# Expert weights used unrounded, in four 32-column strips, instead of in two rounded parts

## What was changed

The rounded parts, their splits and the ring of four are gone. The chunks lie unrounded in a ring of 18 slots, and a slot is free again once TensorE has used its chunk. The operands are plain fp32. The 96 tokens form three groups of 32, and the output of a product stands in four strips of 32 PSUM partitions: strips 0 to 2 hold the three groups for columns 0 to 767, 256 at a time, and strip 3 holds the last 256 columns of group 0, then 1, then 2. Inputs and hidden rows are transposed by VectorE in 32x32 blocks instead of by TensorE. Three experts form one pass of the loop.

```diff
+Q = 32
+WIDE = 256
+MOE_N = 3 * WIDE
+MATS = "guy"
+RING = 18
+STEPS = 3
+LOOPS = EXPERTS // STEPS - 1
+STREAM = 12 * EXPERTS
...
-        wt = put("wt", [P, 6, 4096], 0)
+        wt = put("wt", [P, RING, 2048], 0)
...
-        w_parts = [put(f"w_parts{k}", [P, 2, 2048], kb, F32R) for k, kb in enumerate((96, 112, 128, 160))]
...
-        m_xt = [put(f"m_xt{k}", [P, DT, P], 176 + 4 * k, F32R) for k in range(2)]
-        m_hidt = [put(f"m_hidt{k}", [P, DT, P], 184 + 4 * k, F32R) for k in range(2)]
+        m_y2 = put("m_y2", [CAP, D], 170)
+        m_xt = [put(f"m_xt{k}", [P, DT, CAP], 176 + 3 * k) for k in range(STEPS)]
+        m_hidt = [put(f"m_hidt{k}", [P, DT, CAP], 160 + 3 * k) for k in range(STEPS)]
...
+                def load(n, q=0):
+                    mat, k, e = chunk_of_stream(n)
+                    w = {"g": exp_w_gate, "u": exp_w_up, "y": exp_w_down}[mat]
+                    s = n % RING
+                    sp.dma_start(wt[:, s, :].rearrange("p (t f) -> p t f", t=2),
+                                 block_of(w[l, at(e, STEPS, q)], 2 * k, 2, 0, D)).then_inc(slot_full[s], 16)
...
+                for n in range(14, RING):
+                    load(n)
+                with sp.Fori(0, LOOPS) as q:
+                    for n in range(RING, RING + 12 * STEPS):
+                        chunk_used(sp, l, n - RING, q)
+                        load(n, q)
+                for n in range(RING + 12 * STEPS * LOOPS, STREAM):
+                    chunk_used(sp, l, n - RING)
+                    load(n)
...
-                chunk(f"ple{l}", 0, srcs[0])
-                chunk(f"ple{l}", 1, srcs[1])
+                for c in range(2):
+                    chunk_used(sp, l, STREAM - STREAM % RING + c)
+                    chunk(f"ple{l}", c, srcs[c])
...
-                def product_of_parts(phase, key, lhs, i, between=None):
-                    both = [fill(pe, f"{phase}{l}", f"{key}{f}", i) for f in range(2)]
+                def strips(phase, j, mat, lhs, q=0, between=None):
+                    (low, low_full), (high, high_full) = [fill(pe, f"{phase}{l}", (mat, j, half), q) for half in range(2)]
                     for k in range(4):
-                        c = 4 * MOE_USES.index(key) + k
-                        pe.wait_ge(moe_wl[l], chunk_count(phase, c, i))
-                        w = w_parts[c % RING][:, :, :].rearrange("p k (j f) -> p k j f", f=D)
-                        for f, (b, full) in enumerate(both):
-                            for j in range(2):
-                                for x, part in ((0, 0), (1, 0), (0, 1)):
-                                    last = nc.tensor.matmul(b[:, :], lhs[x][:, 2 * k + j, :],
-                                                            w[:, part, j, f * HALF:(f + 1) * HALF],
-                                                            start=(k == j == 0 and x == part == 0),
-                                                            stop=(k == 3 and j == 1 and part == 1))
-                            if k == 3:
-                                last.then_inc(full, 1)
-                        if k < 3:
-                            last.then_inc(moe_wused[l], 1)
+                        n = stream_chunk(phase, j, mat, k)
+                        pe.wait_ge(slot_full[n % RING], at(slot_loads(l, n), 32 if phase == "moe" else 0, q))
+                        w = wt[:, n % RING, :].rearrange("p (t f) -> p t f", t=2)
+                        for t in range(2):
+                            kt = 2 * k + t
+                            for r in range(3):
+                                out = low[:, r * WIDE:(r + 1) * WIDE] if r < 2 else high[:, 0:WIDE]
+                                for strip in range(4):
+                                    g, first = (strip, r * WIDE) if strip < 3 else (r, MOE_N)
+                                    last = nc.tensor.matmul(out[strip * Q:(strip + 1) * Q, :],
+                                                            lhs[:, kt, g * Q:(g + 1) * Q],
+                                                            w[:, t, first:first + WIDE],
+                                                            start=(kt == 0 and r != 1), stop=(kt == DT - 1 and r != 0))
+                                if kt == DT - 1 and r == 1:
+                                    last.then_inc(low_full, 1)
+                        last.then_inc(moe_wused[l] if k < 3 else high_full, 1)
                         if k == 1 and between is not None:
                             between()
...
+                def step(phase, j, n, q=0):
+                    columns_ready_of(n + 1, q)
+                    for mat in "gu":
+                        strips(phase, j, mat, m_xt[(j + 1) % STEPS], q)
+                    hidden_ready(n + 1, q)
+                    strips(phase, j, "y", m_hidt[j], q)
...
+                with pe.Fori(0, LOOPS) as q:
+                    for j in range(STEPS):
+                        step("moe", j, j, q)
+                for j in range(STEPS):
+                    step("end", j, STEPS * LOOPS + j)
+                hidden_ready(EXPERTS)
+                strips("down", 0, "y", m_hidt[0], 0, lambda: embedding_inputs(l))
...
-                def splits(phase, i, *cs):
-                    for c in cs:
-                        dve.wait_ge(moe_wh[l], chunk_count(phase, c, i))
-                        k = LAST_DOWN[c] if phase == "down" else c % 12
-                        v.tensor_tensor(w_parts[c % RING][:, 1, :], wt[:, k // 2, k % 2 * 2048:k % 2 * 2048 + 2048],
-                                        w_parts[c % RING][:, 0, :].bitcast(F32), ALU.subtract).then_inc(moe_wl[l], 1)
...
+                def input_columns(j, n, q=0):
+                    dve.wait_ge(moe_rows[l], at(16 * (n + 1), 0 if isinstance(q, int) else 16 * STEPS, q))
+                    for b in range(4):
+                        for g in range(CAP // Q):
+                            last = v.transpose(m_xt[j][b * Q:(b + 1) * Q, :, g * Q:(g + 1) * Q],
+                                               m_x[g * Q:(g + 1) * Q, :]
+                                               .rearrange("p (k q i) -> p k q i", q=4, i=Q)[:, :, b, :])
+                    last.then_inc(moe_xt_set[l], 1)
+                def hidden(phase, j, to, q=0):
+                    written = {"first": 0, "moe": j + 1, "end": STEPS * LOOPS + j + 1}[phase]
+                    if written:
+                        dve.wait_ge(moe_hidt_set[l], at(written, STEPS if phase == "moe" else 0, q))
+                    for half in range(2):
+                        cols = slice(2 * WIDE * half, 2 * WIDE + WIDE * half)
+                        drained(dve, f"{phase}{l}", ("g", j, half), q)
+                        b, done = filled(dve, f"{phase}{l}", ("u", j, half), q)
+                        v.tensor_tensor(m_hid[:, cols], m_silu[:, cols], b[:, 0:cols.stop - cols.start], ALU.mult)\
+                            .then_inc(done, 1)
+                    for half in range(2):
+                        drained(dve, f"{phase}{l}", ("u", j, half), q)
+                    for b in range(4):
+                        for g in range(CAP // Q):
+                            v.transpose(m_hidt[to][b * Q:(b + 1) * Q, 0:6, g * Q:(g + 1) * Q],
+                                        m_hid[g * Q:(g + 1) * Q, :]
+                                        .rearrange("p (k q i) -> p k q i", q=4, i=Q)[:, :, b, :])
+                    for b in range(4):
+                        for g in range(CAP // Q):
+                            last = v.transpose(m_hidt[to][b * Q:(b + 1) * Q, 6:8, g * Q:(g + 1) * Q],
+                                               m_hid[CAP:P, g * WIDE:(g + 1) * WIDE]
+                                               .rearrange("p (k q i) -> p k q i", q=4, i=Q)[:, :, b, :])
+                    last.then_inc(moe_hidt_set[l], 1)
...
```

More of the change, by code:

```diff
@@ L118, in leave, with stream_chunk, chunk_of_stream, used_count @@
         self.local, self.i, self.per = 0, 0, 0
[L121 to L133, removed]
+def stream_chunk(phase, j, mat, k):
+    m = {"first": -2, "moe": 3 * j, "end": 3 * (STEPS * LOOPS + j), "down": 3 * (EXPERTS - 1) - 2}[phase]
+    return 4 * (2 + m + MATS.index(mat)) + k
+def chunk_of_stream(n):
+    if n < 8:
+        return MATS[n // 4], n % 4, 0
+    if n >= STREAM - 4:
+        return "y", n % 4, EXPERTS - 1
+    i, c = (n - 8) // 12, (n - 8) % 12
+    return MATS[c // 4], c % 4, i + (c < 8)
+def used_count(n):
+    return 3 * (n // 4) + n % 4 + 1 if n % 4 < 3 else 3 * (n // 4 + 1) + 1
+def slot_loads(l, n):
+    earlier = sum(k % RING == n % RING for k in range(STREAM))
+    return 16 * (l * earlier + n // RING + 1)
 def psum_keys(keys):
@@ L418, in build, with moe_keys @@
         bank = [ctx.enter_context(nc.psum_tensor(f"bank{b}", [P, HALF], F32)) for b in range(8)]
-        psum, slot = Plan(8), Plan(12)
-        moe_gu = [("g0", 0), ("u0", 1), ("g1", 2), ("u1", 3)]
```

(231 more changed lines are left out.)

119 lines of the change are left out of this document (21 added, 98 removed).

## The computation

```python
def expert_choice_moe(h, router_w, w_gate, w_up, w_down):
    ...
    aff = jax.nn.softmax((xt @ router_w).astype(F32), axis=-1)
    gates, idx = lax.top_k(aff.T, cap)
    xe = xt[idx]
    hid = jax.nn.silu(jnp.einsum('ecd,edf->ecf', xe, w_gate)) * jnp.einsum('ecd,edf->ecf', xe, w_up)
    ye = jnp.einsum('ecf,efd->ecd', hid, w_down) * gates[..., None].astype(h.dtype)
    y = jnp.zeros((n_tok, D), h.dtype).at[idx.reshape(-1)].add(ye.reshape(-1, D))
    return y.reshape(B, S, D)

def trunk(...):
    for i in range(DEPTH):
        ...
        h = h + expert_choice_moe(rms_norm(h, ffn_norm[i]), router_w[i], exp_w_gate[i], exp_w_up[i], exp_w_down[i])
        h = h + per_layer_embedding(h, p[i], ple_norm[i], ple_w_up[i], ple_w_gate[i])
    return rms_norm(h, final_norm)
```

## Baseline

| what | value |
|---|---|
| median of three timed runs | 2402.29 us (2400.91 to 2403.64) |
| span of the profiled execution | 2401.1 us |
| TensorE matmul busy | 2350.0 us, 98% of the span |
| VectorE busy | 1772.0 us, 74% |
| ScalarE busy | 1361.9 us, 57% |
| chain that ended last, share of TensorE | 93%, of it 44% in the mixture's products (L1716) |
| splitting of the mixture's weights | VectorE 874.3 us (L2318), ScalarE 734.0 us (L1245) |

### Its profile

One profiled execution on the slowest core, in us unless ns is written; L12 is line 12 of the kernel. 1 busy time (PEld: TensorE's weight loads), 2 busy tenths in 40 slices (PEclk: granted clock), 3 DMA queues, 4 the chain that ended last, 5 costly groups with the idle time before them and its releaser, 6 DMA issues.

```text
span 2401.1 us, 34575 instructions
## 1 busy us (share of the span) xinstructions
PE 2350.0 (98%) x12246; PEld 1960.3 (82%) x12246; DVE 1772.0 (74%) x2021; ACT 1361.9 (57%) x1495; POOL 295.8 (12%) x353
## 2 busy tenths in 40 slices
PE   9999999999989999999999999999999999999997
PEld 8888888888778888888878888887788888888886
DVE  7565566465779888888865677666688888888864
ACT  5233233232457777777774455444267777777762
POOL 1000000000111112111121101000111211121111
PEclk9999999999999999999999999999999999999999
DMA  7323333222589999999972533332699999999941
GB/s 253 123 92 128 110 110 128 73 91 92 202 330 394 394 390 389 396 394 389 393 222 56 140 96 103 89 101 80 215 366 389 390 394 394 389 388 396 353 143 44
DMA packets 209775, 577.41 MB, mean 240 GB/s; under 512 B 23185, under 2 KB 64657, under 8 KB 209553
## 3 DMA queue, kind: packets, MB, share of 16 engines
q1 hardware_dynamic: 195056, 530.55, 59.3%
q0 software_dynamic: 14624, 45.63, 7.6%
HBM read 547.82 MB, written 30.43 MB: 241 GB/s over the span
## 4 chain that ended last, share of the span: by engine, by line
PE 93%; DVE 3%; DMA 1%; ACT 1%; issue 1%; SPq 0%; POOL 0%; DVEq 0%; POOLq 0%; ACTq 0%
PE bank L1716 44%; PE bank L1566 41%; PE bank L1489 4%; PE bank L1910 1%; PE bank L1892 1%; DVE d_parts L655 1%; DMA m_x<-rows_normed,idx_t 1%; PE bank L1496 0%; DMA raw<-in_ret_w_in 0%; ACT d_parts L646 0%; ACT xt L1107 0%; PE bank L1603 0%; DVE n_b L2462 0%; PE bank L1932 0%; DMA rows_summed<-m_y,idx_out 0%
## 5 line engine op out<-in xcount | busy, mean ns | idle before, releaser
L2318 DVE TENSOR_TENSOR w_parts<-wt,w_parts 128x2048 fp32r<-128x2048 f32 x384 | 874.3, 2289 | 132.0 <-ACT w_parts L1245 125.2
L1245 ACT CAST w_parts<-wt 128x2048 fp32r<-128x2048 f32 x384 | 734.0, 1913 | 190.8 <-PE bank L1716 182.5
L1716 PE MATMUL bank<-w_parts,m_xt 128*128 128x512 f32 x2976 | 689.5, 390 | 2.1 <-ACT m_y L1303 2.1
L1716 PEld LDWEIGHTS bank<-w_parts,m_xt 128*128 128x128 f32 x2976 | 556.0, 188 | 117.7 <-issue 2.9
L1716 PE MATMUL bank<-w_parts,m_hidt 128*128 128x512 f32 x1632 | 382.8, 393 | 3.0 <-DVE m_hidt L2310 3.0
L1566 PE MATMUL bank<-d_parts,xt 128*128 128x512 f32 (+1 forms) x1872 | 382.0, 360 | 1.9 <-DVE d_parts L655 1.8
L1716 PEld LDWEIGHTS bank<-w_parts,m_hidt 128*128 128x128 f32 x1632 | 305.7, 189 | 66.5 <-issue 3.3
L1566 PEld LDWEIGHTS bank<-d_parts,xt 128*128 128x128 f32 x1872 | 313.1, 189 | 54.8 <-issue 3.0
L655 DVE TENSOR_TENSOR d_parts<-raw,d_parts 128x512 fp32r<-128x512 f32 (+1 forms) x168 | 215.5, 1295 | 107.2 <-ACT d_parts L646 106.2
L646 ACT CAST d_parts<-raw 128x512 fp32r<-128x512 f32 (+1 forms) x168 | 183.4, 1107 | 195.7 <-PE bank L1566 185.3
L1566 PE MATMUL bank<-xt,d_parts 128*128 128x512 f32 (+1 forms) x1488 | 278.2, 342 | 5.4 <-DVE d_parts L655 3.1
(11 more groups left out here) (202 smaller groups left out, 2154.3 us busy)
## 6 DMA issues: line engine op xcount, KB each, us to landing
wt<-in_exp_w_gate SPq DMA_DIRECT2D x128, 1024.0 KB, 13.6
wt<-in_exp_w_up SPq DMA_DIRECT2D x128, 1024.0 KB, 14.5
wt<-in_exp_w_down SPq DMA_DIRECT2D x128, 1024.0 KB, 13.4
raw<-in_ret_w_in SPq DMA_DIRECT2D x32, 1024.0 KB, 5.1
raw<-in_na_w_in SPq DMA_DIRECT2D x24, 1024.0 KB, 5.2
raw<-in_ret_w_in SPq DMA_DIRECT2D x32, 512.0 KB, 4.6
raw<-in_ret_w_out SPq DMA_DIRECT2D x16, 1024.0 KB, 5.3
raw<-in_ple_w_gate SPq DMA_DIRECT2D x8, 1024.0 KB, 7.6
```

Of the source, the lines that this page charges most:

```text
L1245: nc.scalar.copy(w_parts[c % RING][:, 0, :], wt[:, place // 2, place % 2 * 2048:place % 2 * 2048 + 2048])\
L1716: last = nc.tensor.matmul(b[:, :], lhs[x][:, 2 * k + j, :], w[:, part, j, f * HALF:(f + 1) * HALF], start=(k == j == 0 and x == part == 0) ...
L2318: v.tensor_tensor(w_parts[c % RING][:, 1, :], wt[:, k // 2, k % 2 * 2048:k % 2 * 2048 + 2048], w_parts[c % RING][:, 0, :].bitcast(F32), AL ...
```

## Expected

Gapless TensorE and full DMA engines were taken to bound the mixture almost equally. Per mixture 24 us plus some 4 us, less about 4 us for later embedding weights, were summed to 48 us; forecast 2352 us, range 2325 to 2382 us.

## On the chip

The edit cost 1.0% of the run time.

The kernel became slower: 2426.99 us median of 4 runs (2424.52 to 2429.74) against 2402.48 us (2400.91 to 2403.64), a ratio of 1.0101 with a 95% interval of 1.0089 to 1.0113. The forecast was 2352 us. The profiled execution spans 2424.7 us.

What follows compares the result with a forecast made beforehand.

Steps and rivals of the forecast that it cites:

- Its own terms: Over both mixtures: 24 us each at the end, some 4 us each for earlier loads, less about 4 us for later embedding weights; 48 us.
- four strips run at once: In the mixture's products: 72 x 0.443 = 31.9 us of TensorE for an expert, an estimate, below the present 34.12 us.
- The one way to slower that was named: In the mixture, only two strips run at once: 64 us an expert, near 3350 us; slower by over 0.2% overall had 0.19.
- transfers then set the pace: In the mixture, every byte of weights must still come: 13.4 MB at 392 GB/s, about 34 us an expert.
- TensorE should finish a few us after the last chunk lands: At each mixture's end, 18 slots and nothing between load and product: finish near 1213 us instead of 1237, 24 us counted.
- the first loads did come earlier: In each mixture, earlier loads were to gain some 4 us.
- the lag of 25 us between last landing and last product: At the mixture's end: last load issued by 1206 us, TensorE ending at 1237 us; removing this lag was the gain.

## Afterwards

### Why the prediction was wrong

The main cause of the slower time is an order on ScalarE. The changed program rounds the first chunk of the embedding's weights before it scales the output rows of expert 14 (of 0 to 15). That chunk is queued behind all expert weights and lands at 1231 us; the down product of expert 15, which needs the PSUM banks of those rows, stood for 14.7 us in the first mixture and 13.5 us in the second. With these two items swapped and nothing else, the two waits shrank from 28.2 us to 5.2 us together, and the kernel took 2403.51 us instead of 2426.99 us, while the kernel before took 2402.1 us. So 23.5 of the 24.5 us lost come from there. The forecast of 2352 us was 75 us off: by this loss, and by a gain of some 50 us that did not come. (Its own terms add up to 48 us, which gives 2354 us.)

Point by point:

- That four strips run at once, at an estimated 31.9 us of TensorE for an expert: right. A group of 384 records takes 20.93 us, so one record of 256 columns takes 54 ns, and an expert 31.08 us. Two strips of 64 columns in attention gave 55 ns for a record of 128 columns: with twice the strips, the same spacing carries twice the columns. The one way to slower that was named, only two strips at once (near 3350 us), did not happen; the one that did happen was not named. The Trainium skill, "TensorEngine Tiling (Array Packing)", Key Properties, says that tiles operate independently, and the 54 ns agree.
- That transfers then set the pace, at about 34 us an expert: right in kind, somewhat short in size. With half of the weights left out the swapped kernel fell by 54 us (in it TensorE's stops at the returns of its loop shrank, too, by 17.4 us); the kernel before stayed at 2403 us with half of its weights left out. And when TensorE's loop was written out, 43.5 us of stops vanished, waits for weights rose by 51 us, and the time fell by only 4.5 us. In that run nine experts of the second mixture took 314.0 us, from 1950.2 to 2264.2 us: 34.9 us each, where an expert of the kernel before took 34.12 us. Over 16 experts that is 12 us, an estimate.
- "TensorE should finish a few us after the last chunk lands, near 1213 us", worth 24 us in each mixture: this is the step that failed, twice. In the first mixture it finished at 1250.5 us, where the kernel before finished at 1237.1 us. The first failure is the block above: nothing stood between load and product, but something stood between product and next product, ScalarE's queue. It was to be read in the full diff: the rounding of an embedding chunk stands ahead of the output of the last pass, where the kernel before had the output first.
- The second failure is the date of the last landing, and it took the expected gain. In the kernel before the last chunk was issued at 1205.8 us and landed 5.9 us later, at 1211.7 us. In the changed kernel it was issued at 1205.2 us and landed 23.6 us later, at 1228.8 us (the 27.7 us belong to the chunk before it). I had read an unchanged schedule of transfers into a changed program. Three things are seen in the trace. The rate is 387 instead of 392 GB/s over 480 us, which is 480 x 5 / 392 = 6 us. Embedding inputs and gains, 12 x 64 KB and 2 x 512 KB, now start at 1194 us, beside the last weights, instead of at 1206 us: 1.8 MB, near 5 us at 390 GB/s. And from 1200 to 1210 us, beside these inputs, only 247 GB/s passed in all at a DMA share of 1.04, some 4 us more. Against them the first loads did come earlier, as forecast: 25.2 MB passed from 640 to 720 us instead of 23.3 MB, near 5 us. So the three make up 15 of some 22 us, an estimate; they were not tried one by one, and the rest is open. The lower rate goes with 204 instruction packets instead of 56; that they cause it was not tried. The last chunk before, then the last two of the changed kernel:

```profile
L831 SPq DMA_DIRECT2D wt<-in_exp_w_down x1: 367/367/367, 1205.8 to 1205.8; - x1
DMA to landing us min/median/max: 5.9/5.9/5.9
...
L846 SPq DMA_DIRECT2D wt<-in_exp_w_down x2: 6490/7014/7539, 1198.7 to 1205.2; - x2
DMA to landing us min/median/max: 23.6/25.6/27.7
```

- So the lag of 25 us between last landing and last product did shrink, to 1237.2 - 1228.3 = 9 us in the run with the swap, but the landing moved 17 us later, and the last product of the first mixture ended at 1237 us as before. That of the second ended at 2295.9 us instead of 2300.3 us, and little of this was left at the end: the profiled executions span 2400.4 and 2401.1 us.

Of the gain counted at 48 us the time thus shows nothing, and the block on ScalarE came on top. Had the order been read, the sum would still have promised 2352 us, where the swapped kernel took 2403.51 us.

### What to carry to other kernels

When two limits lie close together, speeding one up gives the distance to the other and no more. Leaving out half of the transfers shows which of the two holds a kernel: here the kernel before stayed at 2403 us, and the changed one, with its order on ScalarE put right, fell from 2403 to 2350 us. An engine that is idle for most of its time can still block through the order of its own program: before it is made to wait for a late load, look for what others need from it sooner. When a program's waits are thinned out, transfers that they held back start earlier, and they may start ahead of what the end depends on.

### What was not expected of the hardware

TensorE stopped for about 5 us whenever its loop of three experts began again, three times in each mixture and twice per return in the second (4.96 and 4.27 us, for example). With the loop written out there were no such stops, so they come with the jump back. Their length went with the load of the DMA engines: with half of the weights left out a return of the first mixture stopped TensorE for 3.2 to 3.5 us, and all returns for 26.1 us instead of 43.5 us. What TensorE waits for there was not tested. An expert has 576 records of products and as many weight loads.

After such a stop, TensorE ran slower for a while. Around one return, with the columns us, busy us (instructions) of TensorE, its weight loads, VectorE, ScalarE and GpSimd, granted clock, DMA share, GB/s:

```profile
867.40:887.80 20.40, 20.40 (x384) 11.69 (x380) 2.58 (x6) 3.38 (x7) 2.75 (x4) 1.00 1.03 380
899.70:904.80 5.10, 0.00 (x0) 0.00 (x0) 1.38 (x4) 2.26 (x5) 1.63 (x2) 0.81 1.02 406
904.90:909.60 4.70, 4.70 (x48) 2.24 (x52) 0.00 (x0) 0.00 (x0) 0.00 (x0) 0.50 1.05 359
909.60:928.00 18.40, 18.40 (x348) 10.40 (x344) 0.22 (x1) 0.87 (x2) 1.12 (x2) 1.00 1.02 385
```

The 5.1 us without a product are followed by 4.7 us at 0.50, the 1.2 GHz level, and then full clock. In the first mixture the 384 records after a return took 22.9 to 23.5 us instead of 20.9.

One core moved 387 to 392 GB/s for 480 us on end. The Trainium skill, "DMA: Bandwidth & Descriptors", Specifications, gives about 358 GB/s as the limit of memory for one core, 716 GB/s of a stack divided by two, and 435 GB/s as that of the fabric; the measurement, with one core at work, decides, and it lies between them.
